# Values' last taps and silu behind the block inversion, two transposes between levels, a Ln, a weight split and 40 gate steps moved

**Profile.** The page is one execution under the profiler, slowest core; times in us unless marked ns, Lnnn a source line. Parts: engine busy times, 40 slices in busy tenths (PEclk is TensorE's granted clock), DMA queues, the critical chain, the costliest instruction groups (busy, mean ns, idle before and its releaser), DMA issues. The chain is left out here.

```text
span 876.7 us, 14176 instructions; the slowest of 8 cores (869.9 to 876.7 us)
## 1 busy us (share of the span) xinstructions
PE 822.3 (94%) x5408; PEld 697.9 (80%) x5408; DVE 518.5 (59%) x1126; ACT 383.0 (44%) x879; POOL 217.6 (25%) x182
## 2 busy tenths in 40 slices
PE   5878899999999999999999999999997999999997
PEld 3547688877887887788788778878886999999996
DVE  6343746485566648556664855666472422498886
ACT  6316533564454356446435644643562320323333
POOL 3611212131131213113121311312110100165654
PEclk9998899999999999999999999999998999999999
DMA  8400410211041021203102210411206829799993
GB/s 247 143 24 1 126 31 25 97 36 50 1 126 31 25 94 37 51 1 110 47 25 81 51 50 1 122 36 30 93 10 192 295 98 285 232 312 326 316 314 114
DMA packets 41554, 93.92 MB, mean 107 GB/s; under 512 B 21776, under 2 KB 24080, under 8 KB 35728
## 3 DMA queue, kind: packets, MB, share of 16 engines
q1 hardware_dynamic: 41488, 93.02, 34.6%
HBM read 91.43 MB, written 1.57 MB: 106 GB/s over the span
## 5 line engine op out<-in xcount | busy, mean ns | idle before, releaser
L366 PE MATMUL psum<-n_hi,w_hi 128*128 128x512 f32 x512 | 228.0, 445 | 18.9 <-DVE n_lo L1322 10.5
L366 PE MATMUL psum<-n_hi,w_lo 128*128 128x512 f32 x512 | 203.1, 397 | 0.0
L366 PE MATMUL psum<-n_lo,w_hi 128*128 128x512 f32 x512 | 202.9, 396 | 0.0
L290 POOL TENSOR_TENSOR w_lo<-w_raw,w_hi 128x1024 fp32r<-128x1024 f32 x31 | 75.2, 2426 | 256.0 <-ACT w_hi L284 238.6
L366 PEld LDWEIGHTS psum<-n_hi,w_hi 128*128 128x128 f32 x512 | 98.2, 192 | 38.5 <-issue 24.1
L366 PEld LDWEIGHTS psum<-n_hi,w_lo 128*128 128x128 f32 x512 | 97.4, 190 | 22.6
L366 PEld LDWEIGHTS psum<-n_lo,w_hi 128*128 128x128 f32 x512 | 98.5, 192 | 14.3 <-issue 2.6
L1542 PEld LDWEIGHTS psum<-scratch,ring 128*128 128x128 f32 x704 | 81.8, 190 | 2.0 <-issue 0.5
L1542 PE MATMUL psum<-scratch,ring 128*128 128x130 f32 x704 | 82.3, 275 | 0.3 <-DVE scratch L1688 0.3
L331 PE MATMUL psum<-n_own,wo 128*128 128x130 f32 (+1 forms) x544 | 71.1, 284 | 0.8 <-PEq L1038 0.8
L331 PEld LDWEIGHTS psum<-n_own,wo 128*128 128x128 f32 x544 | 67.4, 198 | 1.3 <-DVE nsk L423 0.9
(11 more groups left out here) (265 smaller groups left out, 1471.5 us busy)
## 6 DMA issues: line engine op xcount, KB each, us to landing
ring<-w_tail SPq DMA_DIRECT2D x45, 1024.0 KB, 7.3
wo<-w_own SPq DMA_DIRECT2D x34, 512.0 KB, 7.0
w_raw<-w_frame SPq DMA_DIRECT2D x32, 512.0 KB, 3.9
scratch<-x_t SPq DMA_DIRECT2D x16, 256.0 KB, 8.7
w_raw<-w_own SPq DMA_DIRECT2D x6, 512.0 KB, 6.6
blocks_out<-scratch SPq DMA_DIRECT2D x64, 8.0 KB, 1.5
scratch<-blocks_in SPq DMA_DIRECT2D x64, 8.0 KB, 2.0
x_own<-x_t SPq DMA_DIRECT2D x1, 520.0 KB, 13.9
```

The costliest lines, as they stand in the source:

```text
L290: pool.tensor_tensor(w_lo[U % 2][:, :, :], w_raw[U % 2][:, :, :], w_hi[U % 2][:, :, :].bitcast(F32), ALU.subtract).then_inc(lo_split, 1)
L366: mm = pe.matmul(gemm_bank[half], w[U % 2][:, k, :], a[:, k, halves(half)], start=(k == 0 and j == 0), stop=(k == KB - 1 and j == 2))
```

**Timings so far.**

| | before |
|---|---|
| time, median of 3 runs | 881.94 us (877.36 to 882.86) |
| the profiled execution: its own time, and the span of its slowest core | 878.53 us, 876.7 us |
| TensorE (PE) busy | 822.3 us, 94% |
| VectorE, ScalarE, GpSimd busy | 518.5, 383.0, 217.6 us |
| PE waits for rows of the keys' norm (L498) in 7 heads | 0.7 us each |
| PE waits for the read of the attention keys' bank (L423) | 4.6 us in 6 heads |
| PE waits for the values' silu (L390) | 1.4 us in 6 heads |
| PE's first product behind the inverse (L567), last head: wait | 6.3 us |
| one gate step (two matmul records) | 1.12 us for 5 of them, 0.22 us each |
| one 128x512 tap in VectorE (L344) | 0.74 us |
| one `w_raw` load (issued at 550.76 us) and three `wo` loads, 512 KB each | DMA share 0.79, 0.93, 0.48, 0.15 in the four stretches of 3 us from 552 to 564 us |
| exp of the decay in ScalarE (L618), then inv (L620), same head | 555.08 and 556.05 us, ends 556.24 us |
| split of a weight: `w_hi` in ScalarE, `w_lo` in GpSimd | 1.11 us, 2.4 us |

**Computes.**

```python
dn_qkv = jax.nn.silu(causal_dwconv(dn_qkv, dn_conv_w[l]))     # 4 taps, for q, k and v
dq, dk, dv = jnp.split(dn_qkv, 3, axis=-1)
dq = l2norm(to_heads(dq, DN_HEADS, DN_HEAD_DIM))
dk = l2norm(to_heads(dk, DN_HEADS, DN_HEAD_DIM))
...
L = jnp.where(strict, jnp.einsum('bhncd,bhnsd->bhncs', k_beta, k) * decay, 0.0)
rhs = jnp.concatenate([v_beta, k_beta * jnp.exp(g)[..., None]], axis=-1)
sol = lax.linalg.triangular_solve(L, rhs, left_side=True, lower=True, unit_diagonal=True)
...
gate_dn, gate_sb = jnp.split(jax.nn.sigmoid(gate_logits), 2, axis=-1)
mixed = gate_dn * (o_dn @ w_proj_dn[l]) + gate_sb * (o_sb @ w_proj_sb[l])
```

**Modification.** Four things are moved, and none is added or removed. The last two value taps of half 1 go from slot 0 to slots 5 and 6 of the next loop, the values' silu from slot 3 to 8, and their transposes and scaled copies from slot 7 to slots 13 and 15. The query taps and silu come a few slots earlier, and the keys' Ln goes from slot 34 to 33. The split that follows the value projection goes from slot 33 to slot 38. Of the 128 gate steps, 40 stand in slots 9 to 11 of the last head (14 before), and the other 88 in slots 12 to 35.

```diff
-V_TURN_SLOT = 7
+V_TURN_SLOTS = (13, 15)
...
-             (DN_V, 0): (30, 34, 42, 43), (DN_V, 1): (33, 43, SLOTS, SLOTS)}
-Q_TAPS = (25, 28, 30, 30)
+             (DN_V, 0): (30, 34, 42, 43), (DN_V, 1): (33, 43, SLOTS + 5, SLOTS + 6)}
+Q_TAPS = (25, 27, 27, 28)
...
-K_SILU, QG_SILU, V_SILU = 28, 31, 3
+K_SILU, G_SILU, V_SILU = 28, 31, 8
+
+SPLIT_SLOTS = {DN_V: 38}
...
-                if t == HALF_DONE[u, 1] + 1 and U < BIG_UNITS * HEADS:
+                if t == SPLIT_SLOTS.get(u, HALF_DONE[u, 1] + 1) and U < BIG_UNITS * HEADS:
                     made.append(U)
...
-            if t == V_TURN_SLOT:
-                pe.wait_ge(silus, step(h, SILUS, "v1"))
-                for i in (0, 1):
-                    pe.wait_ge(delta_act, step(h, D_ACT, f"kd{i}"))
-                    turn(i, side_bank[i], nv, delta_products)
...
+            for i in (0, 1):
+                if t == V_TURN_SLOTS[i]:
+                    pe.wait_ge(silus, step(h, SILUS, "v1"))
+                    pe.wait_ge(delta_act, step(h, D_ACT, f"kd{i}"))
+                    turn(i, side_bank[i], nv, delta_products)
...
-            if t == TURN_SLOT + 3:
+            if t == TURN_SLOT + 2:
                 act.wait_ge(early_act, step(h, E_ACT, "sqk"))
                 act.activation(logs[:, 1, :], sums[:, 1, :], ACT.Ln, bias=eps[:, :]).then_inc(early_act, 1)
...
+            STEPS_AHEAD = 5 * KB
...
-                steps, slots = GATES * KB, MERGE_SLOT - LAST_SLOTS
-                first, last = (max(0, min(steps, steps * (u - LAST_SLOTS) // slots)) for u in (t, t + 1))
+                steps, ahead, slots = GATES * KB, LEVEL_SLOT - LAST_SLOTS, MERGE_SLOT - LEVEL_SLOT
+
+                def made(u):
+                    if u <= LEVEL_SLOT:
+                        return max(0, STEPS_AHEAD * (u - LAST_SLOTS) // ahead)
+                    return min(steps, STEPS_AHEAD + (steps - STEPS_AHEAD) * (u - LEVEL_SLOT) // slots)
+
+                first, last = made(t), made(t + 1)
```

More of the change, by code:

```diff
@@ L85 @@
 TAP_SLOTS = {(DN_K, 0): (12, 13, 14, 15), (DN_K, 1): (16, 17, 18, 19),
-             (DN_V, 0): (30, 34, 42, 43), (DN_V, 1): (33, 43, SLOTS, SLOTS)}
-Q_TAPS = (25, 28, 30, 30)
+             (DN_V, 0): (30, 34, 42, 43), (DN_V, 1): (33, 43, SLOTS + 5, SLOTS + 6)}
+Q_TAPS = (25, 27, 27, 28)
 READ_SLOTS = {(SB_V, 0): 42, (SB_V, 1): 43}
-K_SILU, QG_SILU, V_SILU = 28, 31, 3
+K_SILU, G_SILU, V_SILU = 28, 31, 8
+SPLIT_SLOTS = {DN_V: 38}
 SIZES = (2, 4, 8)
 def delta_steps():
-    pe = ["gq", "v0", "v1", "qk"]
-    act = ["ck", "kd0", "kd1", "eg", "eT", "vb0", "vb1"]
+    pe = ["gq", "qk"]
+    act = ["ck", "kd0", "kd1", "eg", "eT"]
     dve = ["T", "at", "cq"]
@@ L102, in delta_steps @@
     for level in range(FIRST_LEVEL, LEVELS):
-        pe += [f"P{level}", f"X{level}", f"Y{level}"]
-        act += [f"P{level}", f"K{level}"]
+        i = level - FIRST_LEVEL
+        pe += [f"P{level}", f"X{level}"] + [f"v{i}"] * (i < 2) + [f"Y{level}"]
+        act += [f"P{level}", f"K{level}"] + [f"vb{i}"] * (i < 2)
         dve += [f"X{level}", f"Y{level}"]
@@ L379, in act_silus @@
                     act.activation(nk[:, halves(half)], nk[:, halves(half)], ACT.Silu).then_inc(silus, 1)
-            if t == QG_SILU:
                 act.wait_ge(q_taps, DN_TAPS * (h + 1))
                 act.activation(nq[:, O0:2 * P], nq[:, O0:2 * P], ACT.Silu).then_inc(silus, 1)
+            if t == G_SILU:
                 act.wait_ge(own_read, own_unit(h, DN_G) + 1)
@@ L539, in pe_delta @@
                 as_rows(dbank[1], rows[:, 0, :], (TB - 2, TB - 1), delta_products)
-            if t == V_TURN_SLOT:
-                pe.wait_ge(silus, step(h, SILUS, "v1"))
-                for i in (0, 1):
-                    pe.wait_ge(delta_act, step(h, D_ACT, f"kd{i}"))
-                    turn(i, side_bank[i], nv, delta_products)
             if t == 8:
                 pe.wait_ge(early_act, step(h, E_ACT, "sqq"))
+                pe.wait_ge(delta_act, step(h, D_ACT, "ck"))
                 for n, cols in OWN_COLS.items():
@@ L654, in act_delta @@
                 out(decT[:, O0:2 * P], decT[:, O0:2 * P], ACT.Exp).then_inc(delta_act, 1)
[L655 to L661, removed]
             level, part = level_at(t)
@@ L672, in act_delta @@
                 out(there, kept).then_inc(delta_act, 1)
+            for i in (0, 1):
+                if t == V_TURN_SLOTS[i]:
+                    act.wait_ge(delta_products, step(h, D_PE, f"v{i}"))
+                    for q in range(4):
+                        n = 4 * i + q
+                        last = out(vb[:, chunk(n)], side_bank[i][:, chunk(q)], scale=col(BETA, n))
+                    last.then_inc(delta_act, 1)
             n, part = chunk_at(t)
```

**Estimate beforehand.** The prediction took TensorE, full but for short waits, to bound the kernel, and counted waits: -5 + 12 - 2 = +5 us, less some slack in late heads, about +3 us, giving 885 us, with a range of 873 to 893 us.

**Effect.** New time over old: 1.019, so slower.

The changed kernel took 897.35 us (median of 4 runs, 896.62 to 901.34), the kernel before 882.13 us: 1.019 times as long, with a 95% interval of 1.015 to 1.024. It is slower, by about 15 us between the medians. Ratios compare the means of the runs and leave out those in which the cores of a whole die show a lower clock and a longer time. The profiled execution took 897.12 us, with a span of 895.3 us on its slowest core.

What follows compares the result with a forecast made beforehand.

Steps and rivals of the forecast that it cites:

- The keys' rows: TensorE's waits for the keys' rows: most of 0.7 us goes in seven heads, about 1 us in the first; about -5 us.
- The head start: Taps off VectorE's way let the inversion begin some 0.8 us earlier; by this alone a head gains nothing.
- The cost of the late triangle: Loads enter the queue ahead of the triangle; inversion 1.1 us later, about 2 us in each of six heads: +12 us.
- Where the wait would show: At TensorE's product with the inverse, 13.5 us from the inversion, which it already met with 0.25 us to wait.
- A discount of about 2 us for heads with slack: Some slack in heads that arrive late takes the sum from +5 us to about +3 us.
- The last head: 26 more gate steps, 5.8 us, fit the 6.3 us wait; later meeting, transposes and new stalls leave -2 us.
- The sentence on the strongest way to end slower: Small packets behind the loads come back 2 us later still in six heads, giving 897 us; slower by over 1%: 0.22.

**Why the prediction was wrong.**

The forecast was 885 us, no change that matters, with a range of 873 to 893; the measured time is 897.35 us, slower. The main cause is the one that it named, with its size too small. The split of a weight, moved from slot 33 to 38, frees a buffer later, so that four loads of 512 KB enter the one load queue right ahead of the small DMAs that carry the triangle to its inversion. In the changed kernel the landing of those small DMAs takes 5.1 us instead of 1.5, and VectorE, which never waited for them before, waits 20.1 us. The step of the forecast that failed is the cost of this: it was put at 12 us in six heads and came to about 24, of which 8.8 us are matmuls at the low clock, for which the sum had no term. With that split moved and nothing else the six middle heads took 471 to 478 us instead of 461; with the same split moved and the triangle's DMAs issued ahead of the loads they took 455 to 461 us, and the kernel ran 1.1% faster than before.

The Trainium skill, page "DMA: Bandwidth & Descriptors", section "Queues, rings and completion order", says that each DMA engine consumes the descriptors of a ring in order, and that a DMA's semaphore increment lands only after the earlier writes of that engine. By that rule the triangle's landing is told, on each engine, only behind the data of the loads that this engine was given first. The traces agree: 7.9 us from its first issue to the trip back behind the loads, 4.8 us ahead of them. They don't tell this order from a mere sharing of the busy DMA engines, since every run that relieved the triangle also kept the loads from moving beside it.

Point by point:

- The keys' rows, forecast -5 us: right. The wait of 0.67 us is gone in seven heads and the first head's fell from 3.54 to 1.97 us, together -6.2 us. The reason given was the Ln that no longer stands behind a split. It is only part of it: the rows had also been slowed by the GpSimd split beside them, 0.74 us before and 0.24 us after. The moved split is what counted: moved alone, with the Ln where it was, it took the waits away too, and with the Ln moved and the split left in slot 33 they grew to 0.89 us.
- The head start (the values' taps out of VectorE's way, so that the inversion can begin earlier), forecast as no gain: the ground was that the inverse chain bounds as closely as VectorE's taps. The runs bear it out roughly: with the triangle first, the six heads took 456 to 461 us with the values' work moved and 455 to 461 us without.
- The cost of the late triangle, forecast +12 us, 2 us in each of six heads: this is the step that failed, by its size. The sum was a shift of the inversion by 1.1 us and 0.9 us of transposes behind it. Measured from the keys' rows, the inversion starts 0.9 to 1.0 us later in three of the six heads, near the forecast, but 1.65 us in the mean, and 3.3 us in one head. Above all, the sum had no term for the clock: each wait, of 2.97 to 5.45 us, left the matmuls behind it at the low clock for a while. In the six heads TensorE's busy time for the same matmuls grew from 449.6 to 458.4 us, 8.8 us, and the waits changed by +18.0 us at the read, -4.0 at the rows, -1.4 at the values' silu and -1.6 us at the inverse. These add up to the 19.9 us that the six heads lost; without the gain at the rows it is 24 us, where 12 was forecast.
- Where the wait would show: the forecast put it at the first product that needs the inverse, in slot 12. It came in slot 8, at a read that VectorE does behind the inversion. It made no difference: with that read put ahead of the inversion 22.8 us of waits stood at the inverse instead, and the six heads took the same 478 us.
- A discount of about 2 us for heads with slack: none had any; all six waited.
- The last head, forecast -2 us: wrong in sign by little. From its keys' rows to the end it took 249.9 us instead of 249.1 on the two cores compared, although it saved 0.65 us at the rows; over the eight cores it was 245.9 to 252.3 us after and 246.0 to 249.1 before. The gate steps did fill the wait of 6.3 us for the inverse. But the engines met later, where TensorE stood idle 3.0 us instead of 0.8 and went on at the low clock, and on this core the sixth gate's weights, issued behind the inverse's DMAs, held it for 2.9 us that hadn't been there.
- The sentence on the strongest way to end slower (small packets behind the loads come back 2 us later still) gave 897 us. The number is met, in part by luck: the triangle did come later than summed, but by 0.6 us a head in the mean, and the clock, which it leaves out, is the larger part.

The Trainium skill, page "TensorE: Matmul & The Clock Gate", section "What's actually happening", says that the clock is gated by how busy the engine has been recently. That agrees: after the 3.01 us wait the granted clock was 0.52, and in the kernel before, whose waits in these heads were at most 0.77 us, the mean clock of each of the six heads was 1.00; in the changed kernel it was 0.96 to 0.98.

**What to carry to other kernels.**

Moving an operation that frees a buffer moves the load behind it: look at what that load then stands in front of in its queue, and put small latency-bound DMAs ahead of large ones with slack. A wait of a full TensorE can cost more than itself (here 8.8 us of slower matmuls on 22.5 us of waits, six waits of about 3 us or more), so read the busy time of the same matmuls beside the waits. And when a move gains in one place and loses in another, as this split did, the way out can be the order of the queue and not the move back.

**What the runs showed of the hardware.**

- Four loads of 512 KB, 2 MB together, made the landing of eight DMAs of 8 KB 5.1 us instead of 1.5 when the small ones were issued in the same queue 2 us behind the first load; 10 us behind it, or ahead of it, they landed in 1.5 us.
- TensorE's granted clock fell after single waits of about 3 us in an otherwise full stretch; behind one of them, the first matmul took 0.74 us, the next six 0.63 us each and the seventh 0.56 us, in place of 0.39. The length of the wait alone didn't decide it: in other runs the clock fell after waits of 1.63 to 2.23 us too, and did not after one of 1.86 us (only the split moved) and one of 3.18 us (the split moved and the triangle first).
- Two operations of VectorE on 128x8 took 1.53 us beside a GpSimd subtraction over 128x1024, against 0.24 us alone, and ended with it. The Trainium skill, page "SBUF — State Buffer", section "Who interferes with whom", has it that a VectorE instruction with two SBUF inputs contends with a GpSimd instruction that reads SBUF. This trace agrees: the rows read two SBUF tiles, while a VectorE operation with an input in PSUM just ahead of them, beside the same subtraction, kept its 0.35 us.
